# Interleaving the last recurrence with the branch merge, and reordering the first norm, in a hybrid decoder block on eight cores

## The edit

The chain of head 3 runs together with fifteen groups of the merge (`ma`, `mb`, `bf`, for the first five pairs of `dch` and tile), whose products wait in five buffers of `SA` and `SB_` for the `bg` groups; those come last in each round. The first seven merge panels and the FoX output are asked for as soon as the buffers under them are free, and not after the chain. The residual of the output projection has eight buffers and semaphores of its own. The norm of a tile starts one group later. The second half of the affine (the f32 copy) moves from GpSimd to ScalarE. The MLP starts with four panels of gate and up (`NF`) on tiles 0 and 1, with the statistics of tile 2 after the first two groups; two columns of each gate are kept in `CARRY` for the convolution of tile 2. The MLP's panels are asked for one at a time. The first stage waits for its constants where they are used. Table sizes, regions and waits follow from that.

```diff
--- before.py
+++ after.py
...
@@ -366,19 +368,22 @@
     r = XO_R.again()
     WO += [r.get([128, DC * 128], BF16) for _ in range(6)]
     r = Region(S1AT_R.off + 32896 + 64, 45440 - 32896 - 64)
-    SA = [r.get([128, TT]) for _ in range(2)]
-    SB_ = [r.get([128, TT]) for _ in range(2)]
-    T1 = [r.get([128, TT]) for _ in range(2)]
-    T2 = [r.get([128, TT]) for _ in range(2)]
+    SA = [r.get([128, TT]) for _ in range(5)]
+    SB_ = [r.get([128, TT]) for _ in range(4)]
+    SB_.append(Region(XP_R.off + 94304, 98304 - 94304).get([128, TT]))
     r = S1AT_R.again()
     RT = [r.get([128, DC, TT]) for _ in range(2)]
     r = R_T.again()
-    XF = [r.get([128, TT]) for _ in range(3)]
+    XF = [r.get([128, TT]) for _ in range(4)]
     SQ = [r.get([128, TT]) for _ in range(2)]
     MU, VR = r.get([128, TT]), r.get([128, TT])
+    CARRY = r.get([128, NF, 2])
     r = Region(XO_R.off + 24576, 32832 - 24576)
     AS = [r.get([128, TT]) for _ in range(2)]
     AQ = [r.get([128, TT]) for _ in range(2)]
+    XF += [r.get([128, TT]) for _ in range(2)]
+    r = Region(XP_R.off + 94304, 98304 - 94304)
+    XF += [r.get([128, TT]) for _ in range(2)]
     r = S1AT_R.again()
     HBa = r.get([128, 22, NREAL], BF16)
...
@@ -543,6 +552,8 @@
     def pe_z(banks, ps_name, c, ti, glr, ready):
         i = b.take_bank(banks, ps_name, c, ti)
         pe.wait_ge(*ready)
+        pe.wait_ge("const in", "wlr")
+        pe.wait_ge("consts set")
         nc.tensor.matmul(ps[i][:, 0:512], lhsT=wlr[:, c * 128:(c + 1) * 128], rhs=glr, start=True, stop=True).then_inc(*is_full(i))
         turn(ps_name, c, ti)
@@ -556,9 +567,6 @@
         turn("KX", c, ti)
     def tensor_first():
-        pe.wait_ge("const in", "wlr")
-        pe.wait_ge("const in", "ident")
-        pe.wait_ge("consts set")
         for qt in range(3):
             pe.wait_ge("xo in", qt)
             pe_w40("WGo", qt, TT, xo)
@@ -854,33 +862,46 @@
                 run(pe_own_tokens(D3, "V2", h + 1, PVR[b.slot_of("vr", "v", h + 1)], "v"))
                 run(pe_own_tokens(D3, "R2", h + 1, PVR[b.slot_of("vr", "r", h + 1)], "r"))
             else:
-                run(pe_chain(h))
+                def first_merge():
+                    for w in ("ma", "mb", "bf"):
+                        for n in range(5):
+                            yield from pe_merge(D3, w, n // 3, n % 3)
+                together(first_merge(), 50, pe_chain(h), 20)
     D8 = (0, 1, 2, 3, 4, 5, 6, 7)
+    def pe_merge(banks, w, dch, qt):
+
+        pe.wait_ge("w in", w, dch)
+        i = b.take_bank(banks, w, dch, qt)
+        if w == "bg" and dch == 0:
+            for t in range(3 * qt, 3 * qt + 3):
+                pe.wait_ge("free", "OX", 3, t)
+        if w == "bf":
+            pe.wait_ge("of in")
+        p = PC[b.slot_of("pc", w, dch)]
+        kc = 8 if w == "bf" else DC
+        for dc in range(kc):
+            if w == "bg":
+                rhs = OG[dc // 4][:, dc % 4, qt * TT:(qt + 1) * TT]
+            elif w == "bf":
+                rhs = OF[:, dc, qt * TT:(qt + 1) * TT]
+            else:
+                rhs = xo(dc, qt)
+            m = nc.tensor.matmul(ps[i][:, 0:TT], lhsT=p[:, dc * 128:(dc + 1) * 128], rhs=rhs, start=(dc == 0), stop=(dc == kc - 1))
+            if dc < kc - 1 and dc % 4 == 3:
+                yield
+        m.then_inc(*is_full(i))
+        turn(w, dch, qt)
+        alias(("w used", w, dch), "full", w, dch, qt)
+        yield
+
     def tensor_merge():
...
+        for n in range(5):
+            run(pe_merge(D8, "bg", n // 3, n % 3))
+        for n in range(5, 3 * DC):
+            for w in ("ma", "mb", "bf", "bg"):
+                run(pe_merge(D8, w, n // 3, n % 3))
     def pe_stats(ln, qt, s, q, n):
         i = b.take_bank(D8, "LS", ln, qt)
@@ -906,13 +927,11 @@
                 turn("wo", dch, qt)
                 alias(("w used", "wo", dch), "full", "wo", dch, qt)
                 if qt:
-                    if dch == 1:
+                    if dch == 2:
                         pe_stats(1, qt - 1, AS[(qt - 1) % 2], AQ[(qt - 1) % 2], TT)
-                    if dch > 1:
-                        turn("norm", 1, qt - 1, dch - 2)
-                    if dch == DC - 1:
-                        turn("norm", 1, qt - 1, 14)
-                        turn("norm", 1, qt - 1, 15)
+                    if dch > 2:
+                        for k in range((dch - 3) * 16 // 13, (dch - 2) * 16 // 13):
+                            turn("norm", 1, qt - 1, k)
     def x1b(dc, qt, skip=0):
         return X1b[:, qt, dc * TT + skip:(dc + 1) * TT]
@@ -941,23 +960,27 @@
         alias(("w used", "u", fc), "full", "up", fc, qt)
     def tensor_mlp():
-        pe_stats(1, 2, AS[0], AQ[0], TT)
         k = 0
-        for fc in range(2):
+        for fc in range(NF):
             for f in (pe_gate, pe_up):
                 for qt in range(2):
                     f(fc, qt)
-                    for _ in range(2):
-                        turn("norm", 1, 2, k)
+                    if k:
+                        turn("norm", 1, 2, k - 1)
+                    elif qt:
+                        pe_stats(1, 2, AS[0], AQ[0], TT)
+                    if qt or k:
                         k += 1
                 if f is pe_gate:
                     turn("conv", fc, 0, 682)
-        assert k == DC
-        for fc in range(2):
+        turn("norm", 1, 2, DC - 2)
+        turn("norm", 1, 2, DC - 1)
+        for fc in range(NF):
             pe_gate(fc, 2)
             turn("conv", fc, 682, 1024)
             pe_up(fc, 2)
-        for fc in range(2, FC):
+        assert k - 1 == DC - 2
+        for fc in range(NF, FC):
             for qt in range(3):
                 pe_gate(fc, qt)
             turn("conv", fc, 0, 1024)
@@ -1285,9 +1308,11 @@
                 n = dch * 3 + qt
                 i = b.bank(*item)
                 act.wait_ge("full", *item)
-                if n > 1:
-                    act.wait_ge("free", "bg" if what == "ma" else "bf", (n - 2) // 3, (n - 2) % 3)
-                nc.scalar.activation(out=(SA if what == "ma" else SB_)[n % 2], in_=ps[i][:, 0:TT], func=AF.Sigmoid, scale=1.0,
+                if n > 4:
+                    act.wait_ge("MG", (n - 5) // 3, (n - 5) % 3)
+                else:
+                    act.wait_ge("B", 23)
+                nc.scalar.activation(out=(SA if what == "ma" else SB_)[n % 5], in_=ps[i][:, 0:TT], func=AF.Sigmoid, scale=1.0,
                                      bias=C0).then_inc(*is_free(*item))
             elif what == "wo":
                 dch, qt = it
@@ -1313,6 +1338,10 @@
                 if ln == 1:
                     nc.scalar.activation(out=x1b(dc, qt), in_=RT[qt % 2][:, dc, :], func=AF.Identity, scale=ln1g[:, dc:dc + 1],
                                          bias=ln1b[:, dc:dc + 1]).then_inc(act_out.sem, act_out.tick(("X1b", 1, qt, dc)))
+                    for k in ([dc - 1] if dc else []) + ([dc] if dc == DC - 1 else []):
+                        act.wait_ge("X1b", 1, qt, k)
+                        nc.scalar.activation(out=RT[qt % 2][:, k, :], in_=RT[qt % 2][:, k, :], func=AF.Identity, scale=ln1g[:, k:k + 1],
+                                             bias=ln1b[:, k:k + 1]).then_inc(act_out.sem, act_out.tick(("affine", 1, qt, k)))
                 else:
                     o, n = OUTT[qt]
                     nc.scalar.activation(out=X2b[:, dc, o:o + n], in_=R2[:, dc, o:o + n], func=AF.Identity, scale=ln2g[:, dc:dc + 1],
@@ -1321,7 +1350,9 @@
                 fc, qt = it
                 i = b.bank(*item)
                 act.wait_ge("full", *item)
-                if fc > 1:
+                if fc > 1 and fc < NF and qt < 2:
+                    act.wait_ge("carry", fc - 2)
+                elif fc > 1:
                     act.wait_ge("conv", fc - 2, 1024)
                 if fc < 2:
                     act.wait_ge("gate buffers")
@@ -1713,16 +1744,13 @@
                 n = dch * 3 + qt
                 i = b.bank(*item)
                 dve.wait_ge("full", *item)
-                g = "ma" if what == "bg" else "mb"
-                dve.wait_ge("free", g, dch, qt)
-                t_, s_ = (T1, SA) if what == "bg" else (T2, SB_)
-                if n > 1:
-                    dve.wait_ge("MG", (n - 2) // 3, (n - 2) % 3)
-                nc.vector.tensor_tensor(out=t_[n % 2], in0=ps[i][:, 0:TT], in1=s_[n % 2], op=ALU.mult).then_inc(*is_free(*item))
-                if what == "bf":
+                dve.wait_ge("free", "ma" if what == "bg" else "mb", dch, qt)
+                s_ = (SA if what == "bg" else SB_)[n % 5]
+                nc.vector.tensor_tensor(out=s_, in0=ps[i][:, 0:TT], in1=s_, op=ALU.mult).then_inc(*is_free(*item))
+                if what == "bg":
                     dve.wait_ge("free", "bg", dch, qt)
                     dve.wait_ge("free", "bf", dch, qt)
-                    nc.vector.tensor_tensor(out=MG[:, qt, dch * TT:(dch + 1) * TT], in0=T1[n % 2], in1=T2[n % 2], op=ALU.add).then_inc(
```

(91 more changed lines are left out.)

## The computation

```python
def token_mixers(x, ...):                       # x: (2, 4096, 2048)
    proj = x @ w_in
    gq, gk, gv, gr, glr, fq, fk, fv, ff, ma, mb = jnp.split(proj, offsets, axis=-1)
    o = gla_chunked(q, k, v, log_a)             # 4 heads, 256 keys, 512 values
    o = o * lax.rsqrt(jnp.mean(o * o, -1, keepdims=True) + RMS_EPS) * gla_norm_g
    o = (o.reshape(B, S, GLA_V) * jax.nn.silu(gr)).astype(x.dtype)
    y_gla = o @ w_branch_gla
    of = fox_attention(fqh, fkh, fvh, log_f).reshape(B, S, FOX_W)   # 8 heads of 128
    y_fox = of @ w_branch_fox
    merged = jax.nn.sigmoid(ma) * y_gla + jax.nn.sigmoid(mb) * y_fox
    return merged @ w_out

def conv_gated_mlp(x, w_gate, w_up, conv_w, conv_b, w_down):        # D_FF = 5632
    g = causal_dwconv(x @ w_gate, conv_w, conv_b)                   # width 3
    return (jax.nn.gelu(g) * (x @ w_up)) @ w_down

x = layer_norm(ALPHA * x + mix, ln1_g, ln1_b)
x = layer_norm(ALPHA * x + conv_gated_mlp(x, ...), ln2_g, ln2_b)
x = x + jax.nn.sigmoid(x @ w_ple_gate) * (p @ w_ple_proj)
```

## Baseline

| | before |
|---|---|
| measured time, median of 3 (lowest, highest) | 3583.61 us (3583.01, 3604.48) |
| time of the profiled execution | 3565.41 us |
| its span, slowest core (all cores) | 3564.4 us (3544.4 to 3564.4) |
| granted TensorE clock, mean of the core | 0.957 |
| TensorE busy | 3232.6 us (91%) |
| VectorE, ScalarE, GpSimd busy | 1302.7, 1121.2, 413.9 us |
| DMA share, 1820 to 1840 us | 1.02 |
| TensorE busy, granted clock, 1760 to 1780 us | 13.12 of 20 us, 0.73 |
| the same, 1780 to 1800 us | 11.94 of 20 us, 0.50 |
| the same, 1800 to 1820 us | 4.55 of 20 us, 0.50 |
| the same, 2360 to 2400 us | 0.08 of 40 us, 0.58 and 0.50 |
| VectorE's subtract and multiply of the norm, 48 each | 764 and 832 ns |
| VectorE's residual sum, 48; ScalarE's square, 48 | 505 ns; 575 ns |

### Profiler output for the unedited kernel

How to read it: one execution, slowest core, us unless ns; L and a number is a source line. 1 busy time by engine, 2 the same in 40 slices (tenths; PEclk the granted TensorE clock), 3 DMA queues, 4 the chain that set the end, 5 groups by cost and what they waited for, 6 DMA issues and landing times.

```text
span 3564.4 us, 59553 instructions; the slowest of 8 cores (3544.4 to 3564.4 us)
## 1 busy us (share of the span) xinstructions
PE 3232.6 (91%) x21878; PEld 2040.0 (57%) x21878; DVE 1302.7 (37%) x2159; ACT 1121.2 (31%) x2063; POOL 413.9 (12%) x604
## 2 busy tenths in 40 slices
PE   7898999999998899989969999947999999999759
PEld 4443566666664345555536666624666666666436
DVE  1245456666664103243121111454333333100353
ACT  2345455555557115244221111322111111100232
POOL 1000000000010000000001010752000000133420
PEclk9999999999999999999969999968999999999879
DMA  9511111111154417222045542588444443355524
GB/s 162 94 39 36 32 27 28 28 28 22 27 94 75 86 39 119 36 48 48 1 91 88 103 84 51 116 120 101 73 78 75 74 78 69 65 101 107 91 56 112
DMA packets 88171, 249.70 MB, mean 70 GB/s; under 512 B 11032, under 2 KB 45304, under 8 KB 85456
## 3 DMA queue, kind: packets, MB, share of 16 engines
q0 software_dynamic: 44736, 190.75, 31.9%
q1 hardware_dynamic: 43152, 55.15, 6.6%
HBM read 411.10 MB, written 25.32 MB: 122 GB/s over the span
## 4 chain that ended last, share of the span: by engine, by line
PE 78%; DMA 8%; DVE 5%; ACT 4%; issue 4%; POOL 1%; DVEq 0%; SPq 0%; ACTq 0%; POOLq 0%
PE ps L463 14%; PE ps L880 11%; PE ps L981 9%; PE ps L926 9%; PE ps L937 8%; PE ps L713 7%; PE ps L495 5%; PE ps L732 4%; DMA arena<-xo 4%; PE ps L650 3%; PE ps L996 3%; PE ps L675 3%; DVE arena L1780 1%; DMA arena<-xn 1%; DMA kh_d<-arena 1%
## 5 line engine op out<-in xcount | busy, mean ns | idle before, releaser
L463 PE MATMUL ps<-arena 128*128 128x342 bf16 (+1 forms) x3456 | 708.3, 344 | 19.5 <-DVE arena L1520 7.6
L463 PEld LDWEIGHTS ps<-arena 128*128 128x128 bf16 x3456 | 331.7, 99 | 276.0 <-issue 44.7
L880 PE MATMUL ps<-arena 128*128 128x342 bf16 x2688 | 398.8, 311 | 21.9 <-DMA arena<-wma 11.0
L1166 ACT ACTIVATE arena<-ps,arena 128x342 bf16<-128x342 f32 (+1 forms) x648 | 339.2, 545 | 247.4 <-PE ps L675 232.0
L880 PEld LDWEIGHTS ps<-arena 128*128 128x128 bf16 x2688 | 262.8, 98 | 157.8 <-issue 22.7
L926 PE MATMUL ps<-arena 128*128 128x342 bf16 x2112 | 320.3, 310 | 20.8 <-ACT arena L1314 20.8
L937 PE MATMUL ps<-arena 128*128 128x342 bf16 (+1 forms) x2112 | 316.9, 308 | 0.0
L1400 DVE TENSOR_TENSOR arena<-arena 128x684 f32<-128x684 f32 (+1 forms) x296 | 256.2, 865 | 149.0 <-ACT arena L1166 146.2
L981 PE MATMUL ps<-arena 128*128 128x342 bf16 (+1 forms) x2112 | 305.8, 307 | 0.0
L926 PEld LDWEIGHTS ps<-arena 128*128 128x128 bf16 x2112 | 206.7, 98 | 127.5 <-issue 21.7
L713 PE MATMUL ps<-arena 128*114 128x512 bf16 x1152 | 266.4, 384 | 2.4 <-DMA arena<-wv 2.4
(11 more groups left out here) (185 smaller groups left out, 3169.0 us busy)
## 6 DMA issues: line engine op xcount, KB each, us to landing
arena<-wg POOLq DMA_DIRECT2D x44, 512.0 KB, 6.2
arena<-wu POOLq DMA_DIRECT2D x44, 512.0 KB, 6.0
arena<-wd POOLq DMA_DIRECT2D x32, 704.0 KB, 7.3
arena<-wfox POOLq DMA_DIRECT2D x24, 512.0 KB, 5.1
arena<-xp POOLq DMA_DIRECT2D x6, 2048.0 KB, 51.6
arena<-xn POOLq DMA_DIRECT2D x24, 512.0 KB, 45.0
arena<-wv POOLq DMA_DIRECT2D x5, 2048.0 KB, 16.0
arena<-xo SPq DMA_DIRECT2D x48, 171.0 KB, 3.7
```

Of the source, the lines that this page charges most:

```text
L463: m = nc.tensor.matmul(ps[i][:, 0:n], lhsT=w[:, dc * 128:(dc + 1) * 128], rhs=src(dc), start=(dc == 0), stop=(dc == DC - 1))
L880: m = nc.tensor.matmul(ps[i][:, 0:TT], lhsT=p[:, dc * 128:(dc + 1) * 128], rhs=rhs, start=(dc == 0), stop=(dc == kc - 1))
L1166: nc.scalar.activation(out=p[0:m_, :], in_=ps[i][0:m_, 0:TT], func=AF.Exp, scale=SCL, bias=bias[0:m_, :]).then_inc(*is_free(*item))
```

## Measured

New time over old: 0.9846, so faster.

The changed kernel took 3538.68 us against 3588.89 us of the kernel before in the same comparison, a ratio of 0.9846 with a 95% interval of 0.980 to 0.9892. That is some 50 us, with 88 us forecast, and above the range given. In one of the four executions of the changed kernel the cores of one die showed a granted clock near 0.81 throughout and it took 4022.26 us; such executions are left out of every comparison here. The profiled execution of the changed kernel is one of the four and took 3536.26 us, close to their median. That of the kernel before took 3565.41 us and is not one of the four that it is compared with here (3583.01 to 3604.48), so the two profiles lie only 29 us apart. In the profile of the changed kernel every core ran its first stage at a lower clock; whether the four executions of the kernel before did is not on record.

The account below looks back on a forecast made before the run. TensorE was taken to bound the kernel; gains of 38 us (chain and merge), 50 us (first norm) and 0 us (start) sum to 88 us, so 3583.6 - 88 = 3495 us, 8 in 10 between 3466 and 3530.

Parts of the forecast that it names:

- output projection, first norm and start of the MLP: First norm stage: affines to ScalarE, eight residual buffers and sixteen gate and up groups as cover were to gain 50 us.
- Chain and merge: Last chain and merge: 200 merge matmuls fill the chain's gaps, FoX load hidden; merge ends near 2193, not 2231: 38 us gained.
- Table changes: Last chain: Ln and Exp alternate with merge sigmoids, 1.28 us per change, partly exposed; chain goes from 46 to about 62 us.
- Statistics: First norm: TensorE's 57.6 us wait for the statistics, with GpSimd overfull, relieved by moving affines to ScalarE; part of 50 us.
- Eight residual buffers end the stalls on xo: First norm: eight buffers for the residual (xo) were to end the stalls on its loads; part of the 50 us.
- A wait of 10 to 15 us stays before tile 2: First norm, tile 2: VectorE needs some 42 us after an awaited store; sixteen groups cover 38 us, leaving 10 to 15 us.

## Afterwards

### Why the direction was right and the size wrong

The change took some 50 us off (3588.89 to 3538.68 us), where 88 us were forecast (3495 us, range 3466 to 3530). By stage of the profiled executions the 50 us are 33 us in the last chain and the merge and 17 us in the output projection, first norm and start of the MLP. The shortfall is in the second: 50 us were forecast there. Its main cause is that the store of tile 1 of x1 (the output of the first norm) lands late, behind 96 us of full DMA engines, and a tail of 37.4 us follows its landing before TensorE can take up tile 2.

**Chain and merge, forecast 38 us, measured 33.** This step held, in part by luck. The forecast had the chain, interleaved with fifteen merge groups, last 62 us and the rest of the merge 366, 428 together; the chain lasted 60, and both together 430.6. The rest of the missing 5 us is that the forecast took its length of before, 466 us, from the slowest core, where the median of the cores is 463.6. Behind the chain TensorE of the slowest core waited 5.3 us for two panels of the GLA branch, where the forecast had dense work. Most of the gain is not from filling the gaps: with the chain run alone but the panels and the FoX output still loaded early, chain and merge took 440.6 us, against 463.6 before and 430.6 with the interleaving. The early loads are worth 23 us, the interleaving 10.

**Table changes, forecast partly exposed.** The forecast added 16 us for them to a chain of 46. They cost more, and the chain beneath them was shorter. With Identity in place of the sigmoids beside the chain, chain and merge took 412.8 us, 17.8 us less, and the chain with its fifteen groups took 41 us on core 0, less than the chain alone (45 us). So interleaving would have gained 28 us, and 18 went with the alternation between the tables of Sigmoid and of Ln and Exp. Fourteen loads of 1.283 us each would make up all of it, yet the granted clock rose as well, from 0.90 to 0.93 to 1.00, and the forecast had no term for the clock; how much is load and how much clock is open. The Trainium skill, "ScalarE: Activation LUTs", section "Table sets: the hidden batching unit", says that functions are loaded as named sets and that a switch costs a load; the trace agrees, with a load of 1283 ns at each alternation. Its section "What ACT_TABLE_LOAD costs" gives some 2.66 us for a switch with its drain; here the trace shows the load alone, with gaps of at most 0.1 us between it and ScalarE's instructions before and behind it.

**Statistics, forecast to vanish.** They did: the wait of 57.6 us for GpSimd's sums is 0.3 us, with the affines on ScalarE and the statistics behind the first two gate groups.

**"Eight residual buffers end the stalls on xo": the step that failed.** VectorE still waited 34.5 us for the residual (75.2 before), and its wait for the store of x1 grew from 7.7 to 28.4 us. More buffers help where a load is asked for too late. Here residual loads, stores and eleven MLP panels fell together from 2306 to 2402 us, once statistics and affines no longer held TensorE, and the DMA share was 1.04 to 1.07. TensorE lost about 20 us before tile 1, where the forecast had no wait at all, and 10.6 us behind the store. The forecast counted engines and buffers and not transfers, although the page of before showed a DMA share of 0.8 in the slices from 2317 us on:

```profile
DMA  9511111111154417222045542588444443355524
```

That VectorE's work does not set the pace was tested. With its multiplication left out of the norm, 41.6 us of work, the stretch from the output projection to the last `up` took 803.9 us instead of 801.2: no gain. With seven eighths of the first twelve panels left out it took 779.7 us, and the wait for the store fell to 11.0 us. With the stores issued by ScalarE and not between SyncE's loads it took 803.2 us: the order on one queue is not the cause either. In all seven changed kernels that were profiled, these three among them, the stretch is the time at which the store of tile 1 lands plus the tail behind it plus 583 to 584 us; the store landed 159.0 us after the merge with thin panels, 179.7 in the changed kernel, and 176.2, 187.0 and 193.7 us in three kernels with the same instructions in the stretch. That spread also means that the 17 us gained here would have been 3 to 21 us by the other executions, in none of them the 50 forecast.

The Trainium skill, "DMA: Bandwidth & Descriptors", section "Queues, rings and completion order", says that each engine serves the queue rows in turn, and that an increment of a semaphore lands only after that engine's earlier writes, across its queues; the unmoved waits with the stores on another queue agree with it, though no run tells this from plain occupancy.

**"A wait of 10 to 15 us stays before tile 2": it was about 20 us.** The forecast saw VectorE's work (42 us) and the store, but not how they are strung together. The first product of `up` waits for the store of tile 1 and stands in VectorE's list ahead of the norm of tile 2. From the landing of the store to the end of that norm 37.4 us pass on every core, with thin panels as without, in rounds of 10.4 us. So each microsecond by which the store is late is passed on to tile 2. TensorE has 16 groups, 38 us, to cover it, and the store lands well after the first of them. In this tail it is not the transfers that bind: the DMA share is 0.20, and VectorE works 27 of 38 us. It is a chain of steps on VectorE and ScalarE; with the multiplication left out it took 33.2 us.

**What stays open.** With thin panels the residual still cost 30 us of waits; there the residual and the stores took 81.2% of the DMA engines from 2284 to 2343 us and the panels 14.8%, which points to the residual and the stores themselves, but no run took bytes from them. Why a full DMA share moves 117 GB/s in one stretch and 217 in another is not shown. Another order of VectorE's list, with the norm of tile 2 ahead of the first product of `up`, was not tried.

### What to carry to other kernels

When a wait for an engine is removed, look at what the transfers do in the stretch that remains, and in pieces: over 2220 to 2450 us the DMA share of the changed kernel was only 0.80, and yet it was full for the 96 us that mattered and 0.20 right after. Follow the one transfer that others wait for, here a store, and what is strung behind it. Before filling the gaps of a dependent chain, look at which ScalarE functions the filler brings; here 18 of a possible 28 us went with the alternation of tables. Do the early loads first: alone they gave 23 of the 33 us. And run the same instructions more than once before a stage of some 17 us gain is believed: this one varied by 18 us.

### What the runs showed of the hardware

The first stage had two speeds, whatever the kernel. In the profiled execution of the changed kernel all eight cores showed a granted clock near 0.81 in most stretches from about 50 to 205 us, and 64 matmuls of 128 columns took 4.38 us on core 0, where they took 3.74 us in the kernel before; the stage ended 17.6 us later (236.7 against 219.1 us). With thin panels only cores 4 and 5 showed it, and on them it came back, at 0.81 from about 320 to 450 us, so that their projections ended some 40 us behind those of the other cores. In five more runs, four of which had the same instructions up to that point, no core showed it in the first stage. On core 0 of the changed kernel the clock stood at 1.00, the 2.4 GHz level, from 40 to 45 us with TensorE busy all of the time, and fell from there; from 220 us it was back at 1.00 under the same load. So 0.81 lies between the two levels, and no row names its cause. The Trainium skill, "TensorE: Matmul & The Clock Gate", section "Part 1: The HAM clock gate", tells of a peak-current limiter that takes a whole die to 13/16 of the clock (81.2%) and holds it there while the load lasts. The level agrees. That it takes the die as a whole does not in this stage (cores 6 and 7 stood at 1.00 from 140 to 220 us, beside 4 and 5 at 0.81), nor that it lasts with the load. A comparison of two profiled executions can be off by 18 us through this alone, so stage lengths are the safer measure.

A full DMA share is no fixed rate: at shares of 0.99, 1.04 and 1.07 the same core moved 217, 117 and 131 GB/s.
